# Six of eight output-projection weight blocks loaded before the first program block ends, and the last square root taken ahead of its gelus

## The chip, the cores and the metric

The kernel runs on one core of one Trainium2 chip. The metric is the device time of one execution in microseconds (us). Engine names below are those of the profile: PE is TensorE, PEld its weight loads, DVE VectorE, ACT ScalarE, POOL GpSimd, SP the sync engine, which here only waits on semaphores and issues DMAs ("SPq" rows).

## The reference, cut to what matters

One layer over a sequence of 2048 tokens, width 1024, all float32. `mod` is a conditioning vector cut in six.

```python
hn = modulate(rmsnorm(x, norm1_g), sh1, sc1)
y  = rglru_mixer(hn, ...)              # @ w_out at its end
x  = x + g1 * y
hn = modulate(rmsnorm(x, norm2_g), sh2, sc2)
x  = x + g2 * grouped_moe(hn, ...)     # top 2 of 16 experts
return rmsnorm(x, final_norm_g)

def rglru_mixer(h, ...):
    u = h @ w_in                       # gate half, x half
    x_br = causal_dwconv(x_half)
    r, i = sigmoid(x_br @ wa + ba), sigmoid(x_br @ wx + bx)    # per head
    log_a = -8 * r * softplus(-lam);  a = exp(log_a)
    b = sqrt(-expm1(2 * log_a)) * (i * x_br)
    hs = scan(a, b)                    # hs[t] = a[t] * hs[t-1] + b[t]
    return (hs * gelu(gate_half)) @ w_out
```

## The kernel before, in words

The program has two large blocks in which all five engines run side by side, ordered by semaphores; a block ends for all engines together, and the second starts after that.

**Block one, `norm_and_lru` (lines 61 to 723).** It norms and transposes `x`, and then goes through the 8 channel groups of 128 channels (`channels`, line 137). Each group is worked in two halves of 1024 tokens (`hh` counts the 16 halves), and each half in two pieces of 512. PE projects the x half, then the gate half (`project`, lines 674 to 676; each product is three matmuls, high times high, low times high and high times low parts), and adds the two small gate matmuls of the piece (`gates`, lines 690 to 692). `g_mm` counts finished gate projections: 32 at the end. ACT and DVE finish a half one half late. For half `hh` that is, on ACT: `gates_out` (tanh, lines 293 and 296), `decay` (tanh into T, exp into A, square of A into M, lines 304 to 311; the square waits until the store of half `hh`-1's result has landed, since that leaves from M too), `gelus` (line 318) and `root` (square root of T into M, line 322). On DVE: `root_arg` (line 536, T from M and T, sets `m_ready`, for which `root` waits), `scan_input` (line 541, waits for the root), `scan` (line 547), the carry (line 550), and `finish` (line 522: M times the gelus' GE). SP then stores M to `y_scratch` in DRAM (`store_y`, line 160). In the loop, other work stands between these steps. After the last group there is none: ACT runs `gates_out`, `decay`, `gelus`, `root` in this order (end of `body`), DVE `gated_input`, `root_arg`, `scan_input`, `scan`, `finish`, and SP, after its loop, `store_y` of the last half, `store_mod` (a 2 KB store, then a wait for its landing), and waits for all stores. With that the block ends. Halves are counted from 0, so the last is half 15; the store of half 14 (`store_y(7, 0)`) is the last thing in SP's loop, and behind it SP waits for half 15.

A kernel instruction that waits has the wait on itself: `wait_ge` goes onto the next instruction of its engine, which is a `nop` where one stands between (`gates_out`, line 293) and the ACTIVATE itself where none does (`gelus`, `root`). [...]

**Block two** runs `out_and_route` (the output projection, the residual, the second norm, the routing of tokens) and then `experts`. Its data: `b_ring` (eight slots of 128 x 1024 float32 at byte 132928 of each partition; at first they hold the eight 128-row blocks of `w_out` as loaded, later the normed tokens), `wo_hi` and `wo_lo` (high and low parts of `w_out`), `b_yt` (two slots for token tiles of `y_scratch`). In block one the bytes from 132928 on hold the raw, high and low input weights of `project` and 768 bytes of the raw gate weights.

The order at its start is written out by hand, engine by engine:
- SP (`out_sync`, lines 821 to 860): `y` tile 0, the eight weight blocks (line 835), `x` tile 0, `y` tile 1, `g1row`, three loads `mod_cols` with 4-byte elements (line 841), router weights and bias, `x` tile 1, the rows `sh2`, `sc2`, `g2row` (line 847) and the `norm2_g` row (line 848, into `b_hT`), the fill of the record table, then `y` and `x` tiles 2 to 15 two by two, `y` tile `it` waiting for `ylo` of `it`-2.
- ACT (`out_scalar`): high part of `y` tile 0 (line 866), high parts of the eight weight blocks (line 894, each waiting for its pair's loads), high part of `y` tile 1, then per tile squares, evacuation and so on.
- DVE (`out_vector`): low part of `y` tile 0 (line 928), low parts of the eight blocks (line 1024), low part of `y` tile 1, the columns and the router's weights (lines 1027 to 1032, after the `mod_cols` and router loads), `sc2` (line 1034, after all four row loads), and then per tile `gate` (lines 936 and 939), routing arithmetic, `low`, `scale`.
- PE (`out_tensor`): tile 0 block by block, 48 matmuls, each block after its low part (lines 1210 to 1212); a small sum (line 1241, after line 1030); then per tile one half, the turn of the tile before (line 1220, after line 939), half of the other half, the logits (line 1228), the rest.

Of the kernel before, what the change touches and what calls it, by code (L numbers as in the profile page):

```python
# [4 lines left out]
F32 = mybir.dt.float32  # L5
F32R = mybir.dt.float32r
I32 = mybir.dt.int32
ALU = mybir.AluOpType
# [4 lines left out]
P = 128  # L13
# [19 lines left out]
LESS = 3  # L33
SKIP = 1 << 17
RING = 8


def at_least(it, k):
# [19 lines left out]
        step(s)  # L58


def norm_and_lru(nc, sem, cst, io, cond, y_dram, mod_dram, slots):


    ctx = ExitStack()
    with ctx:
# [62 lines left out]
        msum, bias_in, mrow_ready = sem("mod_sum"), sem("mod_bias_in"), sem("mod_row_ready")  # L128
        pad_filled = sem("pad_filled")

        w_v = io["lru_w_in"][0].rearrange("(k p) n -> p k n", p=P)
        OFF = {"g": 0, "x": D}
        y_v = y_dram.rearrange("t p j n -> p j t n")
# [5 lines left out]
        def channels(eng, body):  # L139

            body(0, False)
            with eng.Fori(1, KD - 1) as j:
                body(j, False)
            body(KD - 1, True)

        @block.sync
        def _(sp):
# [9 lines left out]
            def store_y(j, h):  # L157
                sp.wait_ge(y_ready, 2 * j + h + 1)
                sp.nop(nofuse=True)
                sp.dma_start(y_v[:, ds(j, 1), h * TH:(h + 1) * TH, :].rearrange("p o t n -> p (o t) n"),  # L160
                             M[:].rearrange("p (t n) -> p t n", n=P)).then_inc(y_out, 16)
# [52 lines left out]
            for it in range(XR, NT):  # L214
                load_tile(it)
            channels(sp, body)
            store_y(KD - 1, 1)
            store_mod(KD - 1)
            sp.wait_ge(y_out, 16 * 2 * KD)
# [3 lines left out]
        def _(act):  # L223
# [75 lines left out]
            def decay(hh, j, first):  # L299
                act.wait_ge(tr_ready, (hh + 1) * NH)  # L300
                if not first:
                    act.wait_ge(scan_ready, hh)
                act.nop(nofuse=True)
                nc.scalar.activation(T[:], TR[:], ACT.Tanh, scale=dec[:, 0, ds(j, 1)], bias=dec[:, 0, ds(j, 1)])
                act.nop(nofuse=True)
                nc.scalar.activation(A[:], TR[:], ACT.Exp, scale=dec[:, 1, ds(j, 1)], bias=dec[:, 1, ds(j, 1)])\
                    .then_inc(a_ready, 1)
                act.wait_ge(a_ready, hh + 1)
                if not first:
                    act.wait_ge(y_out, 16 * hh)  # L310
                nc.scalar.activation(M[:], A[:], ACT.Square).then_inc(sq_ready, 1)
# [8 lines left out]
            def root(hh):  # L320
                act.wait_ge(m_ready, hh + 1)
                nc.scalar.activation(M[:], T[:], ACT.Sqrt, scale=0.25).then_inc(root_ready, 1)
# [29 lines left out]
            def body(j, last):  # L352
                begins = not at_least(j, 1)
                for h in range(2):
                    hh = 2 * j + h
                    c = hh * NH
                    before = not (begins and h == 0)
                    jp = j if h == 1 else j - 1
                    if h == 0 and not begins:
                        act.wait_ge(g_mm, 4 * j)  # L360
                        convert("g", j)
                    if before:
                        gates_out(c - 1, 1, jp)
                    if h == 0 and not begins:
                        act.wait_ge(gw_in, 32 * (j + 1))
                        act.wait_ge(gate_mm, 4 * j)
                        nc.scalar.activation(gwh[:], gw[:], ACT.Copy).then_inc(gw_hi_done, 1)
                    if before:
                        decay(hh - 1, jp, begins and h == 1)
                        gelus(hh - 1, begins and h == 1)  # L370
                    branch(j, hh, 0, begins, last)
                    halo(c, 0, False)
                    if begins and h == 0:
                        evacuate(14)
                        evacuate(15)
                    if before:
                        root(hh - 1)
                    high_xb(c, 0)
                    branch(j, hh, 1, begins, last)
                    if not (last and h == 1):  # L380
                        halo(c + 1, 1, h == 1)
                    if begins and h == 0:
                        finish_group(2)
                    if h == 1 and not last:
                        convert("x", j + 1)
                    if h == 0 and begins:
                        act.wait_ge(s_b, 13)
                    if before:
                        act.wait_ge(b_ready, hh)
                    gates_out(c, 0, j)  # L390
                    high_xb(c + 1, 1)
                    if begins and h == 0:
                        finish_group(3)
                if last:
                    gates_out(4 * KD - 1, 1, j)
                    decay(2 * KD - 1, j, False)
                    gelus(2 * KD - 1, False)
                    root(2 * KD - 1)
            channels(act, body)

        @block.vector
# [245 lines left out]
        def _(pe):  # L647
# [31 lines left out]
            def body(j, last):  # L679
# [21 lines left out]
                for h in range(2):  # L701
# [16 lines left out]
                    for n in range(NH):  # L718
# [2 lines left out]
                        project("g", pg[n], (h * NH + n) * NB).then_inc(g_mm, 1)  # L721
                        gates(h, n)
            channels(pe, body)


DOWN = KD * 2 * FE
# [24 lines left out]
def out_and_route(nc, ctx, sem, cst, io, dr, tab, w, g2row):  # L751


    if True:
# [3 lines left out]
        at = -(-nc.sbuf_base // 32) * 32  # L758
        ring = sb("b_ring", [P, RING, D])
        wr = hn = ring  # L760
        x2 = sb("x2", [P, RING, D])
        w["over"] = lambda name, shape, slot, d=F32, skip=0: nc.alloc_sbuf_tensor_at(name, shape, d, offset=at + 4 * (slot * D + skip))
        g1row, sh2, gy, hT = w["g1row"], w["sh2"], w["gy"], w["hT"]
        gain, sc2 = hT, sb("sc2", [P, D])
# [33 lines left out]
        CONSTS = 12  # L798
        w.update(nhalf=nhalf, consts=consts, CONSTS=CONSTS)
        filled, g1_in, rows_in, cols_in = sem("rec_filled"), sem("g1_in"), sem("b_rows_in"), sem("b_cols_in")  # L800
        wr_in = [sem(f"wr_in{k}") for k in range(KD // 2)]
        wo_h, wo_l = sem("wo_h"), sem("wo_l")
        y_in = [sem("by_in0"), sem("by_in1")]
        x_in = [sem(f"bx_in{u}") for u in range(RING // 2)]
# [16 lines left out]
        def out_sync(sp):  # L821
# [9 lines left out]
                    sp.wait_ge(filled, 16)  # L831
                sp.dma_start(x2[:, it % RING], io["x"][0, it * P:(it + 1) * P, :]).then_inc(x_in[it % (RING // 2)], 16)
            load_y(0)
            for k in range(KD):
                sp.dma_start(wr[:, k], w_v[k]).then_inc(wr_in[k // 2], 16)
            load_x(0)
            load_y(1)
# [22 lines left out]
        def out_scalar(act):  # L860
# [26 lines left out]
            def high_w(q):  # L887
                act.wait_ge(w["in"][q], 16 * QLOADS[q])
                dst = w["hi"][:, QAT[q]:QAT[q + 1]] if q < NQ - 1 else w["dn"][:, 0:WE - DOWN]
                nc.scalar.activation(dst, w["raw"][q][:], ACT.Copy).then_inc(w["hi_done"], 1)  # L890
            high(0)
            for k in range(KD):
                act.wait_ge(wr_in[k // 2], 32)
                nc.scalar.activation(wo_hi[:, k], wr[:, k], ACT.Copy).then_inc(wo_h, 1)
            high(1)
            for s in range(1, NT + 1):
                if s + 1 < NT:
# [15 lines left out]
        def out_vector(dve):  # L913
# [107 lines left out]
            low(0)  # L1021
            for k in range(KD):
                dve.wait_ge(wo_h, k + 1)
                v.tensor_tensor(wo_lo[:, k], wr[:, k], wo_hi[:, k].bitcast(F32), ALU.subtract).then_inc(wo_l, 1)  # L1024
            low(1)
            dve.wait_ge(cols_in, 16 * 5)
            v.scalar_tensor_tensor(cols[:, 1], cols[:, 1], 1.0, cols[:, 2], ALU.add, ALU.mult).then_inc(cols_ready, 1)
# [683 lines left out]
def build(nc, io, out):  # L1711
    ctx = ExitStack()
    with ctx:
# [11 lines left out]
        with nc.Block() as block:  # L1725
            @block.gpsimd
            def _(pool):
# [4 lines left out]
                nc.gpsimd.affine_select(out=cst["ident"][:], in_=cst["ident"][:], compare_op=ALU.not_equal, fill=1.0,  # L1732
                                        base=0, pattern=[[-1, P]], channel_multiplier=1).then_inc(made, 1)
                pool.wait_ge(made, 3)
        norm_and_lru(nc, sem, cst, io, cond, y_dram, mod_dram, (dr["h"], dr["x2"]))
        g2row = sb("g2row", [P, D])
        tab = {"blocks_less": sb("t_blocks_less", [P, 1], I32)}
        for n in ("expert", "convert"):
            tab[n] = sb("t_" + n, [P, MAXB], I32)
        tab["row0"] = sb("t_row0", [P, MAXB + 1], I32)  # L1740
        w = {"raw": [sb(f"w_raw{q}", [P, QAT[q + 1] - QAT[q]]) for q in range(2)], "in": [sem(f"raw_in{q}") for q in range(NQ)],
             "hi_done": sem("w_hi_done"), "lo_done": [sem("w_lo_done0"), sem("w_lo_done1")]}
        for n in ("hi", "lo"):
            at = -(-nc.sbuf_base // 32) * 32
# [60 lines left out]
```

## Time and profile before

| | us |
|---|---|
| median of three executions | 1262.69 (1257.14 to 1269.31) |
| the profiled execution, its own time | 1262.1 |
| its span, from the first to the last instruction | 1260.4 |
| PE busy in the span | 1093.1 (87%) |
| DVE, ACT, POOL busy | 768.6, 650.0, 611.9 |

The span is what the trace's rows are counted in (us from its start); 1.7 us of the execution lie around it. Block one is the stretch to about 513.5 us, block two the rest.

### The profile page before, as it was taken

Reading aid. Unit: us, or ns where it says so; the run is one execution under the profiler, and the core shown is the slowest. Engines: PE = TensorE matmul, PEld = TensorE weight load, DVE = VectorE, ACT = ScalarE, POOL = GpSimd, SP = SyncE. Lnnn points to the kernel's source line nnn. Section 1 sums busy time; section 2 is a strip of 40 time slices with the busy share of each in tenths; the row PEclk is TensorE's granted clock in tenths of the full one; section 3 lists DMA queues with packets and bytes.
Section 4 is the critical chain, followed back from the end, with each engine's and each line's share of the span. In section 5 each row is a group of like instructions: output and inputs, shape, how many; then the busy total and the mean of one; then the engine's idle time right before and its main releaser. Section 6 shows DMA issues by size and latency. Waiting matters only on the chain. (4 is left out here: it accounts for less than half of the span.)

```text
span 1260.4 us, 18928 instructions
## 1 busy us (share of the span) xinstructions
PE 1093.1 (87%) x4857; PEld 850.4 (67%) x4858; DVE 768.6 (61%) x1198; ACT 650.0 (52%) x900; POOL 611.9 (49%) x665
## 2 busy tenths in 40 slices
PE   2797999999999997379999992599799999999991
PEld 2686788888888885368888871476466666766660
DVE  3477866667657664536677778356456655656541
ACT  3988766776677666322222212255556655555541
POOL 0061726637447340022567767146555655666553
PEclk9788999999999999689999995699999999999996
DMA  9550334433343312661445627857687887776751
GB/s 362 194 193 29 107 102 135 154 117 121 118 156 118 117 51 83 220 231 69 152 179 189 234 118 267 271 191 252 222 297 245 288 299 245 261 250 231 246 168 51
DMA packets 130871, 231.00 MB, mean 183 GB/s; under 512 B 24104, under 2 KB 91776, under 8 KB 129296
## 3 DMA queue, kind: packets, MB, share of 16 engines
q1 hardware_dynamic: 88976, 118.15, 28.2%
q0 software_dynamic: 23632, 62.49, 13.5%
q10 hardware_dynamic: 18224, 49.90, 11.6%
q8 instruction: 18, 0.29, 0.1%
q14 instruction: 21, 0.17, 0.1%
HBM read 175.87 MB, written 91.31 MB: 212 GB/s over the span
## 5 line engine op out<-in xcount | busy, mean ns | idle before, releaser
L1687 PE MATMUL po<-w_dn,e_ah 128*128 (+1 forms) x312 | 147.1, 616 | 16.9 <-issue 8.9
L1666 PE MATMUL pl<-w_hi,e_xh 128*128 (+1 forms) x312 | 140.9, 452 | 11.8 <-DVE e_xl L1577 6.3
L1210 PE MATMUL po<-wo_hi,b_yh 128*128 128x512 f32 x256 | 105.0, 410 | 28.0 <-DVE wo_lo L1024 28.0
L1668 PE MATMUL pl<-w_hi,e_xl 128*128 (+1 forms) x312 | 124.7, 400 | 0.0
L1667 PE MATMUL pl<-w_lo,e_xh 128*128 (+1 forms) x312 | 124.0, 397 | 0.0
L558 DVE SCALAR_TENSOR_TENSOR XB<-xu,v_cols,XB 128x512 f32<-128x512 f32 x96 | 90.1, 939 | 43.2 <-ACT XB L336 39.5
L1687 PEld LDWEIGHTS po<-w_dn,e_ah 128*128 128x128 f32 x312 | 57.9, 195 | 80.0 <-issue 80.0
L1377 POOL TENSOR_TENSOR e_ob<-e_obs,e_fg 128x1024 f32<-128x1024 f32 x38 | 91.1, 2397 | 32.2 <-ACT e_obs L1495 32.2
L674 PE MATMUL pg<-hT_hi,wg_hi 128*128 128x512 f32 x256 | 103.1, 403 | 0.0
L1211 PE MATMUL po<-wo_lo,b_yh 128*128 128x512 f32 x256 | 101.6, 397 | 0.0
L1212 PE MATMUL po<-wo_hi,b_yl 128*128 128x512 f32 x256 | 101.6, 397 | 0.0
L674 PE MATMUL px<-hT_hi,wx_hi 128*128 128x512 f32 x256 | 100.4, 392 | 0.4 <-DVE hT_lo L451 0.4
L676 PE MATMUL px<-hT_hi,wx_lo 128*128 128x512 f32 x256 | 100.2, 391 | 0.0
L675 PE MATMUL px<-hT_lo,wx_hi 128*128 128x512 f32 x256 | 100.1, 391 | 0.0
L676 PE MATMUL pg<-hT_hi,wg_lo 128*128 128x512 f32 x256 | 100.1, 391 | 0.0
L675 PE MATMUL pg<-hT_lo,wg_hi 128*128 128x512 f32 x256 | 99.9, 390 | 0.0
L632 POOL TENSOR_SCALAR mtmp<-stg,cond 128x512 f32<-128x512 f32 x56 | 86.3, 1541 | 8.7 <-POOL macc L634 4.4
L634 POOL TENSOR_TENSOR macc<-macc,mtmp 128x512 f32<-128x512 f32 x56 | 85.9, 1534 | 4.7
L628 POOL TENSOR_SCALAR macc<-stg,cond 128x512 f32<-128x512 f32 x8 | 11.6, 1448 | 151.4 <-PE n_pt L699 147.6
L1666 PEld LDWEIGHTS pl<-w_hi,e_xh 128*128 128x128 f32 x312 | 60.2, 193 | 35.4 <-issue 25.3
L1504 ACT ACTIVATE e_sq<-e_ab 128x1025 f32<-128x1025 f32 x38 | 40.2, 1058 | 84.6 <-DVE e_ab L1593 79.9
L1471 ACT ACTIVATE e_xh<-b_pt 128x512 fp32r<-128x512 f32 x78 | 42.3, 596 | 72.9 <-issue 43.5
(287 smaller groups left out, 2637.4 us busy)
## 6 DMA issues: line engine op xcount, KB each, us to landing
e_xg<-hn_slots ACTq DMA_DIRECT2D x40, 512.0 KB, 5.4
e_xa<-x_slots ACTq DMA_DIRECT2D x38, 512.0 KB, 3.8
stg<-in_ada_w_dram POOLq DMA_DIRECT2D x32, 512.0 KB, 4.2
w_raw<-in_moe_w_down_dram SPq DMA_DIRECT2D x16, 1024.0 KB, 7.3
w_raw<-in_moe_w_gate_dram SPq DMA_DIRECT2D x32, 384.0 KB, 4.3
w_raw<-in_moe_w_up_dram SPq DMA_DIRECT2D x32, 384.0 KB, 5.7
n_ada<-in_ada_w_dram ACTq DMA_DIRECT2D x4, 2048.0 KB, 18.4
hn_slots<-in_x_dram SPq DMA_DIRECT2D x16, 512.0 KB, 5.4
```

The costliest lines, as they stand in the source:

```text
L558: nc.vector.scalar_tensor_tensor(xb, xu[:, n, w:w + NB], cw[:, w, ds(j, 1)], xb, ALU.mult, ALU.add).then_inc(done, 1)
L674: nc.tensor.matmul(dst[:], whi[br][:, k], hT_hi[:, k, cols], start=(k == 0), stop=False)
L675: nc.tensor.matmul(dst[:], whi[br][:, k], hT_lo[:, k, cols], start=False, stop=False)
L676: last = nc.tensor.matmul(dst[:], wlo[br][:, k], hT_hi[:, k, cols], start=False, stop=(k == KD - 1))
L1210: nc.tensor.matmul(po[u][:, hcols], yh[u][:, tok], wo_hi[:, k, hcols], start=(k == 0), stop=False)
L1211: nc.tensor.matmul(po[u][:, hcols], yh[u][:, tok], wo_lo[:, k, hcols], start=False, stop=False)
L1212: last = nc.tensor.matmul(po[u][:, hcols], yl[u][:, tok], wo_hi[:, k, hcols], start=False, stop=(k == KD - 1))
L1377: nc.gpsimd.tensor_tensor(ob[:], obs[:], fg[:], ALU.mult).then_inc(out_ready, 1)
L1666: nc.tensor.matmul(gu[:], xh[:, tok], hi, start=(k == 0), stop=False)
L1667: nc.tensor.matmul(gu[:], xh[:, tok], lo, start=False, stop=False)
L1668: last = nc.tensor.matmul(gu[:], xl[:, tok], hi, start=False, stop=(k == KD - 1))
L1687: last = nc.tensor.matmul(dst, ah[:, k * P:(k + 1) * P], rows, start=(k == 0), stop=(k == KF - 1))
```

## The change

Six of the eight loads of `w_out` are issued by SP in block one, after its channel loop, as soon as `g_mm` is 32, and ahead of the last half's store; their destination is the same bytes that the ring has in block two. Block two issues the other two. In the last half ACT takes `root` ahead of `gelus`. In block two ACT converts weight blocks 0, 1 and 2 first, then `y` tile 0, then blocks 3 to 7. DVE's order stays, it reads the blocks where they lie.

```diff
-def norm_and_lru(nc, sem, cst, io, cond, y_dram, mod_dram, slots):
+RING_AT, EARLY = 132928, 6
+def norm_and_lru(nc, sem, cst, io, cond, y_dram, mod_dram, slots, wr_in):
...
+        wr = nc.alloc_sbuf_tensor_at("w_out_raw", [P, EARLY, D], F32, offset=RING_AT)
...
             channels(sp, body)
+            wo_v = io["lru_w_out"][0].rearrange("(k p) n -> k p n", p=P)
+            sp.wait_ge(g_mm, 4 * KD)
+            for k in range(EARLY):
+                sp.dma_start(wr[:, k], wo_v[k]).then_inc(wr_in[k // 2], 16)
             store_y(KD - 1, 1)
             store_mod(KD - 1)
...
                     gates_out(4 * KD - 1, 1, j)
                     decay(2 * KD - 1, j, False)
+                    root(2 * KD - 1)
                     gelus(2 * KD - 1, False)
-                    root(2 * KD - 1)
...
             load_y(0)
-            for k in range(KD):
+            for k in range(EARLY, KD):
                 sp.dma_start(wr[:, k], w_v[k]).then_inc(wr_in[k // 2], 16)
...
-            high(0)
             for k in range(KD):
+                if k == 3:
+                    high(0)
                 act.wait_ge(wr_in[k // 2], 32)
-                nc.scalar.activation(wo_hi[:, k], wr[:, k], ACT.Copy).then_inc(wo_h, 1)
+                nc.scalar.activation(wo_hi[:, k], wo_raw(k), ACT.Copy).then_inc(wo_h, 1)
...
-                v.tensor_tensor(wo_lo[:, k], wr[:, k], wo_hi[:, k].bitcast(F32), ALU.subtract).then_inc(wo_l, 1)
+                v.tensor_tensor(wo_lo[:, k], wo_raw(k), wo_hi[:, k].bitcast(F32), ALU.subtract).then_inc(wo_l, 1)
```

`wo_raw(k)` is the early tensor for `k` under 6 and the ring slot else. The four `wr_in` semaphores (one for each pair of blocks) are made ahead of block one and shared.

## Rows read from the trace of the kernel before

**Rows 1.** Stretches: length, busy PE, PEld, DVE, ACT, POOL, then PEclk, DMA share, GB/s

```profile
494.00:510.00 16.00, 1.25 (x6) 0.67 (x4) 7.41 (x6) 9.29 (x10) 0.00 (x0) 0.65 0.11 33
...
549.00:780.00 231.00, 211.29 (x1111) 180.77 (x1109) 155.99 (x468) 55.95 (x74) 139.62 (x166) 0.94 0.45 163
```

**Rows 2.** Timeline of PE: start, duration, engine, line, instruction, idle before it

```profile
523.21 0.76 PE L1210 MATMUL po<-wo_hi,b_yh 128*128 128x512 f32 x1 [27.96 <-DVE wo_lo L1024]
...
535.39 0.39 PE L1212 MATMUL po<-wo_hi,b_yl 128*128 128x512 f32 x1
...
548.38 1.97 PE L1220 MATMUL b_pt<-ident,x 128*128 128x128 f32 x8 [4.77 <-DVE x L939]
```

**Rows 3.** Timeline of ACT, the end of block one

```profile
488.44 1.28 ACT L293 ACT_TABLE_LOAD   x1 [5.76 <-PE n_pt L692]
...
498.90 1.06 ACT L311 ACTIVATE M<-A 128x1024 f32<-128x1024 f32 x1
499.98 1.28 ACT L318 ACT_TABLE_LOAD   x1
501.27 1.08 ACT L318 ACTIVATE GE<-pg 128x512 f32<-128x512 f32 x2
502.37 1.28 ACT L322 ACT_TABLE_LOAD   x1
503.67 1.06 ACT L322 ACTIVATE M<-T 128x1024 f32<-128x1024 f32 x1
```

**Rows 4.** Timeline of DVE, the end of block one

```profile
499.99 1.23 DVE L536 SCALAR_TENSOR_TENSOR T<-M,T 128x1024 f32<-128x1024 f32 x1 [2.12 <-ACT M L311]
504.75 1.23 DVE L541 TENSOR_TENSOR T<-TI,M 128x1024 f32<-128x1024 f32 x1 [3.54 <-ACT M L322]
506.01 2.35 DVE L547 TENSOR_TENSOR_SCAN M<-A,carry,T 128x1024 f32<-128x1024 f32 x1
...
508.59 1.23 DVE L522 TENSOR_TENSOR M<-M,GE 128x1024 f32<-128x1024 f32 x1
```

**Rows 5.** Timeline of SP's DMA issues over the seam (xN: issues merged into one row)

```profile
493.45 16.83 SPq L160 DMA_DIRECT2D y_scratch<-M  x2
...
513.59 0.36 SPq L825 DMA_DIRECT2D b_yt<-y_scratch  x1
514.00 4.99 SPq L835 DMA_DIRECT2D b_ring<-in_lru_w_out_dram  x8
...
520.63 8.24 SPq L841 DMA_DIRECT2D mod_cols<-mod_scratch  x2
528.91 4.19 SPq L841 DMA_DIRECT2D mod_cols<-in_norm_g_dram  x1
...
533.77 0.58 SPq L844 DMA_DIRECT2D router_b<-in_router_b_dram  x1
...
536.29 0.74 SPq L848 DMA_DIRECT2D b_hT<-in_norm_g_dram  x1
```

**Rows 6.** Timeline of ACT, the start of block two

```profile
517.26 1.06 ACT L866 ACTIVATE b_yh<-b_yt 128x1024 fp32r<-128x1024 f32 x1 [12.54 <-DMA b_yt<-y_scratch]
520.75 2.00 ACT L894 ACTIVATE wo_hi<-b_ring 128x1024 fp32r<-128x1024 f32 x2 [2.43 <-DMA b_ring<-in_lru_w_out_dram]
523.30 2.00 ACT L894 ACTIVATE wo_hi<-b_ring 128x1024 fp32r<-128x1024 f32 x2 [0.54 <-DMA b_ring<-in_lru_w_out_dram]
```

**Rows 7.** Timeline of DVE, the start of block two

```profile
518.35 1.23 DVE L928 TENSOR_TENSOR b_yl<-b_yt,b_yh 128x1024 fp32r<-128x1024 f32 x1 [8.54 <-ACT b_yh L866]
521.84 2.36 DVE L1024 TENSOR_TENSOR wo_lo<-b_ring,wo_hi 128x1024 fp32r<-128x1024 f32 x2 [2.26 <-ACT wo_hi L894]
...
536.72 0.17 DVE L1027 SCALAR_TENSOR_TENSOR mod_cols<-mod_cols 128x8 f32<-128x8 f32 x1 [2.36 <-DMA router_b<-in_router_b_dram]
...
544.37 1.23 DVE L1034 SCALAR_TENSOR_TENSOR sc<-sc,b_hT 128x1024 f32<-128x1024 f32 x1 [6.55 <-DMA b_hT<-in_norm_g_dram]
```

**Rows 8.** Bytes moved in 40 equal slices, 500 to 513 us (the last store of block one)

```profile
GB/s 0 0 0 0 0 0 0 0 0 0 0 0 0 0 0 0 0 0 0 0 0 0 0 0 0 0 0 0 0 0 0 0 0 187 290 290 290 290 265 8
```

More of the change, by code:

```diff
@@ L723, in _ @@
             channels(pe, body)
+        return wr
 DOWN = KD * 2 * FE
@@ L760, in out_and_route @@
         wr = hn = ring
+        wo_raw = lambda k: (w["wr"] if k < EARLY else wr)[:, k]
         x2 = sb("x2", [P, RING, D])
+        assert at == RING_AT, at
         w["over"] = lambda name, shape, slot, d=F32, skip=0: nc.alloc_sbuf_tensor_at(name, shape, d, offset=at + 4 * (slot * D + skip))
@@ L800, in out_and_route @@
         filled, g1_in, rows_in, cols_in = sem("rec_filled"), sem("g1_in"), sem("b_rows_in"), sem("b_cols_in")
-        wr_in = [sem(f"wr_in{k}") for k in range(KD // 2)]
+        wr_in = w["wr_in"]
         wo_h, wo_l = sem("wo_h"), sem("wo_l")
@@ L1734, in _ @@
                 pool.wait_ge(made, 3)
-        norm_and_lru(nc, sem, cst, io, cond, y_dram, mod_dram, (dr["h"], dr["x2"]))
+        wr_in = [sem(f"wr_in{k}") for k in range(KD // 2)]
+        wr = norm_and_lru(nc, sem, cst, io, cond, y_dram, mod_dram, (dr["h"], dr["x2"]), wr_in)
         g2row = sb("g2row", [P, D])
@@ L1740, in build @@
         tab["row0"] = sb("t_row0", [P, MAXB + 1], I32)
-        w = {"raw": [sb(f"w_raw{q}", [P, QAT[q + 1] - QAT[q]]) for q in range(2)], "in": [sem(f"raw_in{q}") for q in range(NQ)],
+        w = {"wr_in": wr_in, "wr": wr, "raw": [sb(f"w_raw{q}", [P, QAT[q + 1] - QAT[q]]) for q in range(2)], "in": [sem(f"raw_in{q}") for q in range(NQ)],
              "hi_done": sem("w_hi_done"), "lo_done": [sem("w_lo_done0"), sem("w_lo_done1")]}
```

## The prediction

> **What bounds the kernel now.** I read the busy time by stretches first. PE is the bound: it is at work 87% of the span, and in block two's loop 211.3 of 231 us [rows 1]. So a change pays by what it takes out of PE's holes. The change touches one hole, the seam between the blocks: from 494 to 510 us PE does 1.25 us of work at a mean clock of 0.65 [rows 1], and its first matmul of block two begins at 523.21 after 27.96 us of idling [rows 2]. Then I read the timelines of the engines over the seam, one by one, to find what ends last. There are three stretches in a row.
>
> First, the tail of block one. Nothing is left beside it. ACT ends the square at 499.96, loads gelu's table (1.28), runs two gelus to 502.35, loads sqrt's table (1.28) and takes the root from 503.67 to 504.73 [rows 3]. DVE had the root's argument ready at 501.22 and sits until 504.75; then come the product, the scan, and the product with the gelus, which ends at 509.82 [rows 4]. SP stores it, and block two's first DMA goes out at 513.59 [rows 5]. The reader should see that DVE needs the root first and the gelus only at 508.59, while ACT makes the gelus first.
>
> Second, the loading of `w_out`. `y` tile 0 is asked for at 513.59 and ACT starts on it at 517.26, 3.67 us later [rows 5, 6]. The weight pairs start conversion at 520.75 and 523.30, 2.55 us apart [rows 6]: 1 MB in 2.55 us is some 410 GB/s, so here the transfers set the pace. PE starts at 523.21 and works through tile 0 until 535.78, 12.57 us [rows 2].
>
> Third, SP's chain of issues. The eight weight issues take 4.99 us, 0.62 each. The three loads with 4-byte elements take 12.43 us of SP's time between them, 4.1 to 4.2 each [rows 5]. Only behind them can the router's bias go out (533.77) and the `norm2_g` row (536.29) [rows 5]. DVE waits for the first until 536.72 and for the second until 544.37 [rows 7]. What hangs on that is `sc2`, `gate` and the turn: PE idles 4.77 us until 548.38 [rows 2]. So the last releaser in the seam is the issue of the `norm2_g` row, and every us by which SP reaches it earlier is a us for PE, until PE's own tile 0 and first half of tile 1 become later than it.
>
> **The change part by part.**
>
> *The root ahead of the gelus.* The count of table loads stays two. After the change the table load that stands first in line is sqrt's. If it carries no wait it runs from 499.98 to 501.26, as gelu's does now [rows 3], and the root's argument is there at 501.22 [rows 4]. The root then starts at about 501.28 where it started at 503.67: 2.39 us earlier [rows 3]. In the other case the load waits for the argument too, begins at 501.25, and the root at 502.54: 1.13 us earlier. The row at 488.44, a load that began only when PE was done [rows 3], looks like the second case, but there the wait stands on a nop ahead of the load; here it is on the ACTIVATE. I take 2.39 and keep 1.13 for the range. The gelus move behind the root: root to 502.34, table load and gelus 1.28 + 1.08 to 504.7. DVE needs them after product, scan and carry, at 508.59 less 2.39, so 506.2 [rows 4]; 1.5 us of cover. Everything to the end of block one moves with DVE: SP's second store, then the landing. Gain 2.39, block two starting at 511.2.
>
> [...]
>
> *Six loads in block one.* They wait for the last projection, which ends at about 493.9, and SP has by then just issued the store of half 14 (493.45) [rows 5]; six issues of 0.62 end at 497.7. The 3 MB need 6 x 1.28 = 7.7 us at the pace of the pairs [rows 6]; with the store in front and a latency like that of `y` tile 0 they are in by about 504. In the stretch from 494 to 510 the DMA engines are at 0.11 [rows 1]. SP next wants to store at about 507.5, 9.8 us after its last issue, and the queue is empty by then. Cost in block one: nothing, on that cover. What could suffer is the store of half 14, which ACT's square at 498.90 waits for [rows 3]. An upper bound stands among the rivals; the nearest row is `y` tile 0 in block two, which has eight weight loads right behind it and is used 3.67 us after its issue [rows 5, 6]. At that latency half 14's store lands by 497.1, ahead of 498.90. I take zero.
>
> *Block two.* Times now from SP's first issue, S. Before, the `norm2_g` row's issue stood at S + 22.70 [rows 5]; six issues less make it 6 x 0.62 = 3.74 earlier, S + 18.96. The 4-byte loads keep their 12.43 us: all three cost the same, although the transfers queued ahead of each were very different, so I read it as the price of the issue. The row loads' latency also stays, 544.37 - 536.29 = 8.08 [rows 5, 7]: five 512 KB transfers in a row at 1.28. DVE gets it at S + 27.04, and the turn, 4.01 us behind that in the trace (548.38 - 544.37) [rows 2, 7], stands at S + 31.05.
>
> Is PE ready by then? ACT converts blocks 0 to 2, which are there, in 3.0 us and so is free before `y` tile 0 lands: the new order costs nothing. High part S + 3.67 to 4.73, low part to 5.99, low part of block 0 (2.36 / 2) to 7.2 [rows 6, 7]. PE starts there instead of at S + 9.62. DVE gives a block each 1.18, while PE takes 12.57 / 8 = 1.57 on average [rows 2, 7], so PE is not held again and ends tile 0 at S + 19.8. The two blocks still loaded in block two are asked for at S + 0.4 to 1.7, behind `y` tile 0 alone, and are in by about S + 6.3, needed at S + 7.8. The router's part on DVE starts at S + 23.13 - 3.74 = 19.4 [rows 5, 7], about when PE ends tile 0. PE then has some 5.7 us of tile 1, to S + 26.2, and waits again, for 4.8 us, for the turn at S + 31.05. So PE's own 2.4 us earlier start is not what counts; the 3.74 of SP's queue is. Gain 3.74. From here on the loop waits for nothing but itself (PE busy 91% [rows 1]) and all later work moves as a piece. PE has been idle long in both kernels, so its clock comes back as before.
>
> *Sum*, against the profiled execution (1262.1, of which 1260.4 span): -2.39 - 3.74 = -6.13, so 1256.0. The shown median, 1262.69, is 0.6 higher than that execution; on it the forecast is 1256.6.
>
> **The rivals.**
>
> *The table load waits too* (1.13 + 3.74 = 4.9): 1257.8. For it: the row at 488.44. Against it: the nop there.
>
> *Only the tail moves.* If the row loads land no earlier, because the 4-byte packets' real work on the DMA engines and not their issue is the limit, 2.39 is left: 1260.3. Against it: 0.6 us issues all around, three equal 4.1 us ones.
>
> *The 4-byte loads were held by the backlog.* Before, they are issued while 6 MB stand ahead of them; now some 3 MB. If they issued in 0.6 like their neighbours, the chain would drop another 3 x 3.5 = 10.5 us and PE itself would become the bound at S + 26.2 where the turn stood at S + 31.05: another 4.8, together -10.9: 1251.8. Against it: a backlog would have made the first wait longest, and they are equal [rows 5].
>
> *Slower: the loads share the queue with the store of half 14.* The place is ACT's square at 498.90. If the seven transfers, 3.67 MB, ran interleaved at the pace at which block one's stores move (290 GB/s [rows 8]) they would take 12.7 us and the store would land at about 507 instead of before 498.9: +8.1, against the 6.1 won, so +2.0: 1264.7. It decides from a landing at 505.0 on. Against it: `y` tile 0 lands undisturbed ahead of eight loads. [...] No row here has a store with loads behind it.
>
> **How the numbers follow.** Forecast 0.60; table load waits 0.14; only the tail 0.10; backlog 0.08; slower 0.08. The first three lie between 1256.6 and 1260.3. The three times shown for one kernel are 12 us apart, so I add some 4 us each way: 1250.5 to 1263.0, which takes in the backlog case (1251.8) and leaves out the slower one and the edges. What a measurement of this kernel can tell from no change is about 1%, 12.6 us; no case but one comes near it. Faster by over 1%: 0.06 (the backlog case with luck); slower by over 1%: 0.03; within 1%: 0.91.
>
> **What would show it.** In the profile after: the ACT_TABLE_LOAD of the last root right behind the square and the root at 501.3, DVE's product some 0.1 behind its end, block two's first DMA near 511.2; six weight issues from 494 on with their bytes before 505 and the square still at 498.9; PE's first matmul of block two 7.2 us after SP's first issue; the three 4-byte loads at the old 4.1 us each; the turn 31.05 us after S, still waiting for DVE's residual, with a PE hole of about 4.8 us before it. The turn, 548.38 before, should stand at 542.3. I am wrong if the square moves, if the issues of the 4-byte loads change, or if PE's hole ahead of the turn is gone; and if the seam gives 6 us but the span doesn't, then block two's loop is not the rigid piece I take it for.

## The result, and the profile after

The changed kernel takes 1242.93 us (median of 4, 1239.62 to 1249.71) beside 1259.91 for the kernel before in the same comparison: ratio 0.9885, interval 0.9844 to 0.9926 (an estimate over all executions; the two medians alone stand at 0.9865). Run again with six executions, it gave 0.9897, 0.9858 to 0.9936 (1245.47 beside 1257.56). So it is faster by about 1.1%, some 13 us (1.0 to 1.15% by the two estimates); the forecast was 6.1. The profiled execution has a span of 1242.8 us (its own time 1244.47).

To read the seam without the scatter of the rest I use one stretch in all kernels, the **seam time**: from the start of the last tanh of the gates on ACT (495.35 before, 491.78 after) to the start of the gate of tile 1 on DVE (559.21 before, 543.41 after). It is 63.86 us before and 51.63 after. Only the six early issues begin ahead of it, by 1.4 us. In the table and from here on S is the moment of SP's first issue of block two. The 12.23 us fall into these parts:

| part of the seam | before | after | won | forecast |
|---|---|---|---|---|
| tanh to SP's first issue of block two (S) | 18.24 | 15.82 | 2.42 | 2.39 |
| S to the first 4-byte load | 7.04 | 3.21 | 3.83 | 3.74 |
| first 4-byte load to the `norm2_g` row | 15.66 | 11.89 | 3.77 | 0 |
| that issue to the turn of tile 0 | 12.09 | 12.26 | -0.17 | 0 |
| turn to the gate of tile 1 | 10.83 | 8.45 | 2.38 | 0 |

The timeline of SP's issues, after (start, duration, instruction), answers to [rows 5]:

```profile
490.34 3.77 SPq L222 DMA_DIRECT2D w_out_raw<-in_lru_w_out_dram  x6
...
507.60 0.34 SPq L834 DMA_DIRECT2D b_yt<-y_scratch  x1
507.99 0.90 SPq L844 DMA_DIRECT2D b_ring<-in_lru_w_out_dram  x2
...
510.81 4.08 SPq L850 DMA_DIRECT2D mod_cols<-mod_scratch  x2
514.94 3.44 SPq L850 DMA_DIRECT2D mod_cols<-in_norm_g_dram  x1
518.42 1.72 SPq L852 DMA_DIRECT2D router_w<-in_router_w_dram  x1
...
522.70 0.74 SPq L857 DMA_DIRECT2D b_hT<-in_norm_g_dram  x1
```

The six early issues are done at 494.1, long before SP has anything else to do. The surprise is in the 4-byte loads: the first two now take 4.08 us of SP together where they took 8.24, the third 3.44 instead of 4.19 [rows 5]. (The router's weights behind them took 0.58 before and 1.72 now; part of the holding has moved there.)

The rows of the timeline merge two issues ("x2"). The view of that source line gives them singly, as minimum, median and maximum in ns, with the first and the last start; first the kernel before, then the changed one:

```profile
L841 SPq DMA_DIRECT2D mod_cols<-mod_scratch x2: 477/4099/7721, 520.6 to 521.1; - x2
```

```profile
L850 SPq DMA_DIRECT2D mod_cols<-mod_scratch x2: 444/2020/3595, 510.8 to 511.3; - x2
```

The second starts 0.5 us after the first, so the first is the short one. The three loads took 0.48, 7.72 and 4.19 us before, and 0.44, 3.60 and 3.44 after. They never cost the same: the first goes out like any other issue, and nearly all of the shortening, 4.1 us, is in the second.

The timeline of ACT, after, answers to [rows 3]:

```profile
495.33 1.06 ACT L317 ACTIVATE M<-A 128x1024 f32<-128x1024 f32 x1
496.40 1.28 ACT L328 ACT_TABLE_LOAD   x1
497.70 1.06 ACT L328 ACTIVATE M<-T 128x1024 f32<-128x1024 f32 x1
498.77 1.28 ACT L324 ACT_TABLE_LOAD   x1
```

The table load stands right behind the square and runs while DVE makes the root's argument; the root starts 5.92 us after the tanh instead of 8.32. The square is where it was, 3.55 us after the tanh in both, so half 14's store was not held up.

The timeline of DVE, after, answers to [rows 4, 7]:

```profile
498.79 1.22 DVE L547 TENSOR_TENSOR T<-TI,M 128x1024 f32<-128x1024 f32 x1 [1.14 <-ACT M L328]
...
502.62 1.22 DVE L528 TENSOR_TENSOR M<-M,GE 128x1024 f32<-128x1024 f32 x1
...
530.95 1.23 DVE L1044 SCALAR_TENSOR_TENSOR sc<-sc,b_hT 128x1024 f32<-128x1024 f32 x1 [6.19 <-DMA b_hT<-in_norm_g_dram]
...
543.41 1.23 DVE L946 TENSOR_TENSOR b_gy<-po,b_g1row 128x1024 f32<-128x1024 f32 x1 [3.99 <-PE po L1222]
```

DVE still waits for the `norm2_g` row, which is used 8.25 us after its issue as before (8.08). And the timeline of PE, after, answers to [rows 2]:

```profile
514.80 0.77 PE L1220 MATMUL po<-wo_hi,b_yh 128*128 128x512 f32 x1 [23.12 <-DVE wo_lo L1034]
...
534.96 1.10 PE L1230 MATMUL b_pt<-ident,x 128*128 128x128 f32 x8 [0.76 <-DVE x L949]
```

PE starts at S + 7.20, to the hundredth as forecast. The hole ahead of the turn is 0.76 us instead of 4.77, and the turn itself takes 1.10 us instead of 1.97. The two stretches of 5 us from the turn on, first of the kernel before, then of the changed one (length, busy PE, PEld, DVE, ACT, POOL, then the granted clock, DMA share, GB/s):

```profile
548.30:553.30 5.00, 4.92 (x16) 4.25 (x17) 2.44 (x3) 2.17 (x3) 1.93 (x6) 0.50 0.81 309
```

```profile
534.90:539.90 5.00, 4.94 (x33) 4.45 (x33) 2.42 (x2) 2.18 (x3) 1.94 (x6) 1.00 0.78 295
```

PE is busy all the time in both, but at 0.50 it gets 16 matmuls done and at 1.00 it gets 33. Before, the clock behind the hole was at its lower level, 0.50; two experiments below show that the hole is the cause.

### The profile page after: what moved, and what is told of

Same layout as the page of the kernel before. It is cut to its first block and busy times, and to the rows that moved or that the text cites. A ratio compares the mean times of both kernels' runs of the same rounds, so it can differ in the third digit from the quotient of the medians.

```text
span 1242.8 us, 18928 instructions
## 1 busy us (share of the span) xinstructions
PE 1089.0 (88%) x4857; PEld 847.8 (68%) x4858; DVE 766.1 (62%) x1198; ACT 649.0 (52%) x900; POOL 606.3 (49%) x665
## 5 line engine op out<-in xcount | busy, mean ns | idle before, releaser
L1697 PE MATMUL po<-w_dn,e_ah 128*128 (+1 forms) x312 | 146.8, 615 | 18.2 <-issue 12.6
L634 POOL TENSOR_SCALAR macc<-stg,cond 128x512 f32<-128x512 f32 x8 | 11.1, 1386 | 151.9 <-PE n_pt L705 148.4
```

Of the source, the lines that this page charges most:

```text
L1697: last = nc.tensor.matmul(dst, ah[:, k * P:(k + 1) * P], rows, start=(k == 0), stop=(k == KF - 1))
```

## The experiments

All kernels and what their seams came to. "Outside" is the span less the seam time. Five of them (4-byte loads first, hole filled, late row, two blocks early, y tile first) were executed only once, so of these I read the seam alone. The changed kernel's seam came out at 51.63 and 51.15, so I read nothing into a difference of half a us.

| kernel | seam | hole before the turn | turn to gate | span | outside |
|---|---|---|---|---|---|
| before | 63.86 | 4.77 | 10.83 | 1260.4 | 1196.5 |
| changed | 51.63 | 0.76 | 8.45 | 1242.8 | 1191.2 |
| changed, again | 51.15 | 0.61 | 8.46 | 1245.8 | 1194.7 |
| root alone | 61.44 | 4.66 | 11.14 | 1249.9 | 1188.5 |
| loads alone | 53.44 | none | 8.40 | 1248.6 | 1195.2 |
| 4-byte loads first (on before) | 59.36 | 3.26 | 8.47 | 1257.2 | 1197.8 |
| hole filled (on before) | 62.02 | 0.91 | 8.46 | 1258.6 | 1196.6 |
| late row (on changed) | 56.55 | 3.72 | 11.02 | 1245.0 | 1188.5 |
| two blocks early | 57.97 | 4.89 | 10.00 | 1250.9 | 1192.9 |
| y tile first | 51.14 | none | 8.46 | 1242.0 | 1190.9 |
| small loads first | 51.14 | 0.85 | 8.47 | 1247.8 | 1196.7 |
| warm-up | 50.75 | 1.26 | 8.46 | 1243.6 | 1192.9 |
| small first, 36 warm-ups | 51.73 | none | 8.41 | 1246.4 | 1194.7 |
| rows and warm-up | 49.19 | none | 8.37 | 1244.5 | 1195.3 |

**The root alone.** The kernel before, with this in the last half:

```diff
-                    gelus(2 * KD - 1, False)
                     root(2 * KD - 1)
+                    gelus(2 * KD - 1, False)
```

> The kernel before with only the last root put ahead of its gelus. Seam time is the time from the start of the last tanh of the gates (ACT, into TR) to the start of the gate of tile 1 (DVE, into b_gy): 63.86 us before, 51.63 after. Theory: the table load runs beside DVE's argument, so the seam gets 2.4 us shorter and nothing else changes: first DMA of block two 15.8 us after that tanh (18.24 before), seam 61.5, the 4-byte loads still 4.1 us of SP each, PE idle 4.8 us before the turn, time ratio about 0.998. Rival (the table load waits for the argument): seam 62.7.

Seam 61.44: 2.42 shorter, S 15.85 us after the tanh. The 4-byte loads of this kernel, in the timeline of SP's issues:

```profile
514.85 8.04 SPq L841 DMA_DIRECT2D mod_cols<-mod_scratch  x2
522.93 3.78 SPq L841 DMA_DIRECT2D mod_cols<-in_norm_g_dram  x1
```

So the root gives its 2.4 us and touches nothing behind it. In whole times: 0.9988, 0.9955 to 1.0021, which holds 0.998 and no change alike.

**The loads alone.** The changed kernel with gelus and root exchanged back:

```diff
-                    root(2 * KD - 1)
                     gelus(2 * KD - 1, False)
+                    root(2 * KD - 1)
```

> The changed kernel with gelus and root in the old order, so only the early loads and ACT's new order in block two. Theory: the two parts add: seam 51.63 + 2.4 = 54.0 us (63.86 before), with the 4-byte loads at 4.1 us for two and 3.4 for the third, and the clock at full speed over the turn. Rival (the long gain came from an interplay of both parts, or was chance): the seam is nearer to 63.86 - 3.74 = 60.1. Time ratio about 0.992 by the theory.

Seam 53.44, ratio 0.9947 (0.9916 to 0.9977). The loads give 10.42, the root 2.42, together 12.84 where both together gave 12.23 and 12.71. They add. (In whole time the seam's 10.42 us would be a ratio of 0.992, which is at the very edge of the interval.) The 4-byte loads behave as in the changed kernel, so it is the early loads that shorten them:

```profile
514.63 3.99 SPq L850 DMA_DIRECT2D mod_cols<-mod_scratch  x2
518.66 3.44 SPq L850 DMA_DIRECT2D mod_cols<-in_norm_g_dram  x1
```

**The 4-byte loads ahead of the weights.** The kernel before with SP's order changed:

```diff
             load_y(0)
+            (the three loads into cols)
             for k in range(KD):
                 sp.dma_start(wr[:, k], w_v[k]).then_inc(wr_in[k // 2], 16)
...
-            (the three loads into cols)
```

> The kernel before with the three 4-byte loads issued right behind y tile 0, ahead of the eight weight loads, when hardly anything is queued ahead. Theory (their issue is stretched by the transfers queued ahead of them): some 2.0 us of SP each, 6.1 for the three. Rival (4.1 us is the price of 1024 elements, as the prediction read it): 12.4 for the three. The weights come later by that time, so the seam as a whole is longer by some us in the rival's case.

The timeline of SP's issues in this kernel:

```profile
511.80 1.05 SPq L836 DMA_DIRECT2D mod_cols<-mod_scratch  x2
512.89 1.74 SPq L836 DMA_DIRECT2D mod_cols<-in_norm_g_dram  x1
514.68 4.02 SPq L839 DMA_DIRECT2D b_ring<-in_lru_w_out_dram  x8
...
520.83 7.15 SPq L844 DMA_DIRECT2D router_b<-in_router_b_dram  x1
```

And the two merged ones singly:

```profile
L836 SPq DMA_DIRECT2D mod_cols<-mod_scratch x2: 428/502/577, 511.8 to 512.3; - x2
```

This goes beyond the theory's 2.0. With only `y` tile 0 ahead, the first two 4-byte loads take 0.43 and 0.58 us of SP, like any other issue, and the third 1.74. The second took 7.72 behind the weights. And the router's bias, 0.58 us in the kernel before, takes 7.15 here, behind three 4-byte loads, the router's weights and twelve transfers of 512 KB. So I read the time of an issue as a holding of SP by what is queued ahead, whichever instruction comes then (7.15 us at this 8 KB load); the elements of the instruction itself are not the price (0.58 and 7.72 us for the same second load).

Most of the holding has only moved, though: SP reaches the `norm2_g` row at S + 19.81 instead of S + 22.70, 2.9 us earlier and not 9.6. The weights came later here and PE began 1.1 us later (28.94 us after the tanh). The seam is 4.5 us shorter than before by an exchange of lines alone: the turn comes 2.1 us earlier, and the stretch from turn to gate is 2.4 us shorter since the hole ahead of the turn is 3.26 us and the clock stays up, at 1.00 (next experiments).

**PE's hole filled.** The kernel before with work for PE that nobody uses:

```diff
                 main(s, 0, range(KD))
+                if s == 1:
+                    for _ in range(18):
+                        nc.tensor.matmul(pt[:, 0:NB], yh[1][:, 0:P], wo_hi[:, 0, 0:NB], start=True, stop=True)
```

> The kernel before with 18 extra matmuls whose result nobody uses in PE's hole ahead of the turn of tile 0. Theory: the hole of 4.8 us costs more than itself, since PE's clock falls in it; with the hole filled the turn still starts at the same place, 53.0 us after the last tanh, but the next stretch to the gate of tile 1 takes 8.4 us instead of 10.83, so seam 61.5 instead of 63.86. Rival (the shorter stretch in the changed kernel has another cause): 10.8, seam 63.9.

PE's timeline and then DVE's gate of tile 1:

```profile
541.30 4.24 PE L1250 MATMUL b_pt<-wo_hi,b_yh 128*128 128x512 f32 x18
546.46 1.09 PE L1220 MATMUL b_pt<-ident,x 128*128 128x128 f32 x8 [0.91 <-DVE x L939]
```

```profile
554.92 1.23 DVE L936 TENSOR_TENSOR b_gy<-po,b_g1row 128x1024 f32<-128x1024 f32 x1 [4.01 <-PE po L1212]
```

From turn to gate 8.46 us instead of 10.83, with nothing but useless matmuls added. So the hole of 4.8 us cost 2.4 us beyond itself. (The turn came 0.5 us later, 53.56, by the rows' landing; hence the seam 62.02.)

**The hole opened again.** The changed kernel with the `norm2_g` row asked for behind the fill and tile 2's loads:

```diff
-            sp.dma_start(gain[:], io["norm2_g"][0].partition_broadcast(P)).then_inc(rows_in, 16)
...
                 load_y(it)
                 load_x(it)
+                if it == 2:
+                    sp.dma_start(gain[:], io["norm2_g"][0].partition_broadcast(P)).then_inc(rows_in, 16)
```

> The changed kernel with the norm2_g row asked for three transfers later (behind the fill and tile 2's loads), which opens PE's hole ahead of the turn again. Theory (the clock is a part of the gain of its own): the turn comes some 3.8 us later, and the stretch from the turn to the gate of tile 1 takes 10.8 us again instead of 8.45, so the seam is 51.63 + 3.8 + 2.4 = 57.8 us. Rival (the clock has no part): 8.45 stays, seam 55.4.

PE's timeline, and the stretch of 5 us from the turn:

```profile
541.23 1.97 PE L1231 MATMUL b_pt<-ident,x 128*128 128x128 f32 x8 [3.72 <-DVE x L950]
```

```profile
541.00:546.00 5.00, 4.77 (x16) 4.10 (x17) 2.60 (x3) 2.17 (x3) 1.77 (x6) 0.50 0.51 181
```

The clock is at 0.50 again and the stretch behind the turn 11.02 us. The turn itself came only 2.35 us later, not 3.8: the row was asked for 0.87 us later (S + 15.97) and used 9.74 us after that instead of 8.25. I had counted three transfers at full pace on top; why it was less is open. The clock's part is shown from both sides: a hole filled on the kernel before, a hole opened on the changed one.

**Two blocks early instead of six.**

```diff
-RING_AT, EARLY = 132928, 6
+RING_AT, EARLY = 132928, 2
...
-                if k == 3:
+                if k == 2:
                     high(0)
```

> The changed kernel with two blocks asked for early instead of six, six in block two. Theory (SP is held at the 4-byte loads by what is queued ahead): with four more transfers ahead of them the first two take between 4.1 us (four fewer) and 8.2 (two more) together, some 6.5 to 8, and the third nearly 4; the hole of PE is back at some us, and the seam is 57 to 60. Rival (the issue has a fixed price and the changed kernel's was chance): 8.2 and 4.2, seam 51.63 + 4 x 0.62 + 4 = 58 as well; here the issue times decide.

The issues of this kernel:

```profile
511.51 3.08 SPq L844 DMA_DIRECT2D b_ring<-in_lru_w_out_dram  x6
...
516.23 7.87 SPq L850 DMA_DIRECT2D mod_cols<-mod_scratch  x2
524.15 3.71 SPq L850 DMA_DIRECT2D mod_cols<-in_norm_g_dram  x1
```

```profile
L850 SPq DMA_DIRECT2D mod_cols<-mod_scratch x2: 700/3914/7129, 516.2 to 517.0; - x2
```

The seam, 57.97, is as both theories had it, and the durations alone don't decide either: 7.87 and 3.71 are close to the 8.04 and 3.78 of the root alone, which has all eight weights ahead. What decides is when SP is through with the second 4-byte load. That is S + 15.28 before, with twelve large transfers ahead of it, S + 12.98 here with ten, and S + 7.29 in the changed kernel with six. Each transfer fewer brings SP 1.15 to 1.42 us forward, 1.33 on average. A weight's issue takes 0.62 and its transfer 1.28 (half of the pairs' 2.55 us [rows 6]), so SP goes by the pace of the transfers. The rival's fixed issue times would have given 0.62 each. That it is the draining of the queue which lets SP go on is read from this pace; the queue itself is in no row.

**ACT's new order undone.** The changed kernel with `high(0)` first again:

```diff
-                if k == 3:
+                if k == 0:
                     high(0)
```

> The changed kernel with ACT's old order in block two (y tile 0 first, then all eight blocks). Theory: ACT gets the first weight block's high part at S + 5.7 where DVE needs it at S + 6.0, so PE still starts at S + 7.2 and the seam stays 51.6 within 0.3. Rival (the new order is a part of the gain): PE starts 1 us or more later.

Seam 51.14, PE's start 23.04 us after the tanh (23.02 in the changed kernel). The new order on ACT gains nothing here; it is cover only, as the prediction had it.

**Further along the same way.** Since SP's queue was the bound, the small loads can go ahead of `y` tile 1, `x` tile 0 and the g1 row too:

```diff
             for k in range(EARLY, KD):
                 sp.dma_start(wr[:, k], w_v[k]).then_inc(wr_in[k // 2], 16)
-            load_x(0)
-            load_y(1)
-            (the g1 row)
             (the three loads into cols, router weights and bias)
+            load_y(1)
+            load_x(0)
+            (the g1 row)
             load_x(1)
```

> The changed kernel with the three 4-byte loads and the router's two put right behind y tile 0 and the two weight blocks, ahead of y tile 1, x tile 0 and the g1 row. Theory: the 4-byte loads take some 3 us of SP together, SP reaches the norm2_g row about S + 10 instead of S + 15.1, the row lands about S + 18, and PE's own work (12.6 to 13.5 us for tile 0, 5.7 for half of tile 1) becomes the bound, so the turn moves only from S + 27.4 to about S + 26.5 and the seam from 51.63 to about 50.8. Rival (the price is in the elements): 7.5 us or more for the three, turn unchanged.

```profile
512.79 1.19 SPq L847 DMA_DIRECT2D mod_cols<-mod_scratch  x2
514.02 4.35 SPq L847 DMA_DIRECT2D mod_cols<-in_norm_g_dram  x1
```

```profile
L847 SPq DMA_DIRECT2D mod_cols<-mod_scratch x2: 434/574/713, 512.8 to 513.3; - x2
```

Seam 51.14 against 50.8 expected, and 51.15 for the changed kernel in its second profile: no gain. The three took 5.54 us of SP, not 3, and DVE still waited for the row. The third alone took 4.35, more than in the changed kernel, with only three large transfers but two 4-byte loads ahead. So I read the 4-byte loads as a part of what holds the issues behind them: in all these kernels every issue of the seam that held SP for over 2 us stood behind at least one of them. No gain beyond the changed kernel in whole time: 0.9898 (0.9864 to 0.9931).

PE starts block two at its lower clock. In the changed kernel it runs 5.5 us at 0.50 from 514.80 on, and tile 0 takes 13.5 us (before: 3.0 us at 0.50, and 12.6 us). So I added small matmuls to raise the clock ahead of it:

```diff
+            for _ in range(20):
+                nc.tensor.matmul(pt[:, 0:P], cst["ones"][:], cst["ident"][:], start=True, stop=True)
             pe.wait_ge(ylo, 1)
             main(0, None, range(KD)).then_inc(mm, 1)
```

> The changed kernel with 20 small matmuls whose result nobody uses at the start of PE's block two (36 took 11.0 us in an earlier run, so 20 take some 6). Theory: PE does tile 0 in 11 us instead of 13.5, but the turn waits for DVE and the norm2_g row at S + 27.4 as before, so PE's hole ahead of the turn grows from 0.76 to some 3.3 us and the clock falls again in it: turn unchanged, the stretch behind it 10 to 10.8 us instead of 8.45, seam 53 to 54, that is slower than the changed kernel by 2. Rival (3 us don't lower the clock): seam 51.6.

This went another way than I wrote. PE's timeline (each of these float32 matmuls has two records, so 20 stand as x40):

```profile
507.74 7.19 PE L1248 MATMUL b_pt<-ident,ones 128*128 128x128 f32 x40 [15.96 <-PEq L66]
516.08 0.47 PE L1220 MATMUL po<-wo_hi,b_yh 128*128 128x512 f32 x1 [1.14 <-DVE wo_lo L1034]
...
534.17 1.09 PE L1230 MATMUL b_pt<-ident,x 128*128 128x128 f32 x8 [1.26 <-DVE x L949]
```

Tile 0 ran at the full clock (1.00) in 11.0 us, but it began 1.2 us later, because `y` tile 0 landed later in this run, and the rows landed a little earlier; the hole was 1.26 us and the clock stayed. Seam 50.75, where I expected 53 to 54. The whole time, 0.9956 (0.9911 to 1.0), shows no gain over the changed kernel; what it shows of a loss is less than its interval.

The two together, `range(36)` for the matmuls and SP's order with the small loads first:

> The small loads first as in the other kernel, and 36 small matmuls whose result nobody uses at the start of PE's block two. Theory: PE's clock is up when the first weight block is ready, so tile 0 takes 11 to 11.5 us instead of 13.5; with the rows in early nothing else is late, so the turn is at about S + 24.2 and the seam 48.4 us. Rival (DVE's low parts or the extra matmuls themselves hold tile 0): 50 or more.

```profile
509.17 11.01 PE L1248 MATMUL b_pt<-ident,ones 128*128 128x128 f32 x72 [15.96 <-PEq L66]
519.93 0.48 PE L1220 MATMUL po<-wo_hi,b_yh 128*128 128x512 f32 x1
```

PE began 26.63 us after the tanh instead of 23.02. Of these 3.6 us some 1.5 are `y` tile 0, which landed late again, and some 2.1 the extra matmuls: they lasted 11.0 us, while DVE had the first block's low part ready at about 517.8; seam 51.73, ratio 0.9905 (0.9875 to 0.9935). The rival won. Last, 20 of them, the rows early and the g2 row on a semaphore of its own:

```diff
             (the three loads into cols, router weights and bias)
             load_y(1)
-            load_x(0)
-            (the g1 row)
-            load_x(1)
-            for dst, q in ((sh2, 1), (sc2, 2), (g2row, 3)):
+            for dst, q in ((sc2, 2), (sh2, 1)):
                 sp.dma_start(dst[:], ...).then_inc(rows_in, 16)
             sp.dma_start(gain[:], ...).then_inc(rows_in, 16)
+            (the g1 row)
+            load_x(0)
+            load_x(1)
+            sp.dma_start(g2row[:], ...).then_inc(g2_in, 16)
...
-            dve.wait_ge(rows_in, 16 * 4)
+            dve.wait_ge(rows_in, 16 * 3)
...
+            dve.wait_ge(g2_in, 16)
             gate(NT - 1)
```

> The same 20 matmuls, and SP's order changed so that the rows are in early as well: behind y tile 0 and two weight blocks the 4-byte loads and the router's, y tile 1, three rows, the g1 row, x tiles 0 and 1, and the g2 row last with a semaphore of its own. Theory: nothing but PE is late; tile 0 from S + 7.2 in 11.0 us, 0.3, half of tile 1 in 5.7: the turn at S + 24.2 with no hole, clock kept, seam 48.4 us against 51.63 for the changed kernel. Rival (a wait that I don't see, or y tile 0 landing late beside the small packets): 50 or more.

```profile
519.37 0.47 PE L1223 MATMUL po<-wo_hi,b_yh 128*128 128x512 f32 x1 [1.25 <-DVE wo_lo L1036]
...
536.06 1.03 PE L1233 MATMUL b_pt<-ident,x 128*128 128x128 f32 x8
```

The turn follows PE's own work without a hole, 24.99 us after S, and the seam is 49.19: the shortest of all, 2.4 us under the changed kernel, 0.8 over the forecast, while `y` tile 0 was 1.1 us late. The whole time, 0.9897 (0.9872 to 0.9923), can't be told from the changed kernel's.

**The changed kernel again**, with more executions:

> The changed kernel once more, unaltered, with more runs of both. Theory (the change acts in the seam alone, 12.2 us of 1258): ratio 0.990, seam 51.6 within 0.6, and what lies outside the seam between 1188 and 1198 us as in all profiles so far. Rival (the medians of the first runs, 17 us apart, were right and some gain lies outside the seam): 0.9865.

Ratio 0.9897, seam 51.15, outside 1194.7. The seam's gain accounts for it: 12.2 to 12.7 us of 1258 is a ratio of 0.990. The outside column accounts for the wider gap of the first medians: over all 14 profiles it goes from 1188.5 to 1197.8 us, with no relation to the edits, and the first pair of profiles happened to differ there by 5.3 us, which made a span 17.6 us shorter out of a seam 12.2 shorter.

## Why the prediction was wrong

**Right.** The root: 2.39 forecast, 2.42 in the changed kernel and in the root alone; the table load ran ahead of the wait. The load began 0.01 us after the square's end and the root 0.02 us after the load's end. Up to the first 4-byte load the six issues gave 3.83 where 3.74 was forecast. No cost in block one: the square did not move, so the slower rival fell. PE's start at S + 7.2 was exact, the row's latency held within 0.2 us, and ACT's new order was cover.

**Wrong, the step that failed.** "The 4-byte loads keep their 12.43 us: all three cost the same, although the transfers queued ahead of each were very different, so I read it as the price of the issue." They took 7.52 in the changed kernel, and 2.8 us where almost nothing was ahead. The premise was a misread row: 8.24 us for two merged issues was taken as 4.1 each, but they were 0.48 and 7.72, and the third 4.19. With that, the argument against the backlog rival ("they are equal") falls too. The way from the first of them to the `norm2_g` row shrank by 3.77 us: 4.1 in the second load, 0.75 in the third, less 1.14 that moved to the router's weights.

In the terms of the sum: six loads fewer were priced at their issue, 6 x 0.62 = 3.74. But SP came forward by 1.33 us for each transfer fewer, and so they were worth about their transfer, 6 x 1.28 = 7.7; the row's issue came 7.60 us earlier (S + 15.10 instead of S + 22.70). I had the mechanism as a rival at 0.08, with the issues of the 4-byte loads at 0.6 and PE's own work as the bound, 10.9 us in all. The holding did not vanish, it shrank by two fifths; that 10.9 is near the seam's 12.23 is chance, since the clock's share is not in it.

**Wrong, a second step.** The text spoke of PE's clock only at the start of block two ("comes back as before"), and had a hole of 4.8 us ahead of the turn before and after. It took no account of what the hole did. In the kernel before, the clock was at 0.50 for 5 us behind it [rows 2: a turn of 1.97 us, 1.10 now]. The turn came 3.7 us earlier than the forecast's S + 31.05, and PE was ready at S + 26.6 where 26.2 was forecast (tile 0 took 13.5 us, at the lower clock, 0.50, for 5.5 us, instead of 12.6 with 3.0; the wait for the router's part fell away). So the hole was 0.76 us instead of 4.85, the clock stayed at 1.00, and 2.38 us came on top. 2.42 + 3.83 + 3.77 - 0.17 + 2.38 = 12.23. Why PE's clock took 5.5 us to rise at the start of block two, and 3.0 before, is open.

**The chances.** The forecast's range of 1250.5 to 1263.0 was laid about a single sum with the scatter added, and around a median of 1262.69 from three executions; with 11 to 19 executions the kernel before is at 1257.6 to 1258.8. It gave 0.91 to a result within 1% and 0.06 to faster by more; the measured 1.0 to 1.15% lie just beyond that edge, with intervals that reach to both sides of it.

## What to carry to other kernels

Time that an engine spends in issuing a DMA need not be the price of that DMA (the second 4-byte load took SP 0.58 to 8.31 us by its place): look at the same form of issue with less queued ahead, or move it, before it enters a sum as fixed. Take merged rows apart first: an average of 4.1 us hid one issue of 0.5 and one of 7.7. Here a load taken out from ahead of the held issue was worth 1.33 us, about its transfer (1.28) and not its issue (0.62). The change of order moved the holding to another issue (7.15 us at the router's bias); such a change pays if the load that somebody waits for stands ahead of it. And where a forecast shortens a hole of PE, ask whether the clock falls in that hole: the one of 4.77 us cost 2.4 us beyond its length.

## What the runs showed of the hardware

- The first 4-byte load (1024 elements) took SP 0.43 to 0.70 us in 13 of the 14 kernels (1.57 in the last, rows and warm-up), whether one large transfer stood ahead or twelve. The second took 0.58 with one 512 KB transfer and a 4-byte load ahead, 0.58 to 1.13 with three, 2.75 to 4.10 with six, 7.1 with ten and 7.6 to 8.3 with twelve. An 8 KB load took 0.58 or 7.15 us by its place. How many transfers or elements it takes to hold an issue was not measured.
- PE's clock stayed at its full level (1.00) over holes of 0.61, 0.76, 0.85, 0.91, 1.26 and 3.26 us ahead of the turn (behind each the turn took 1.09 or 1.10 us, and turn to gate 8.45 to 8.47), and was at its lower one (0.50 as the turn began) behind holes of 3.72, 4.66, 4.77 and 4.89 us (a turn of 1.97, and turn to gate 10.0 to 11.1). What it depends on besides was not tried.
- The table load of the last root, whose wait is on the ACTIVATE itself, ran ahead of that wait: in the changed kernel from 496.40 to 497.68, while DVE made the root's argument until 497.64, and in the root alone from 496.32 to 497.60, with DVE until 497.57. These 1.28 us lay beside another engine's work. The one ahead of the tanh of `gates_out`, where the wait is on a `nop`, began only after 5.76 us of idling for PE (at 488.44 before, at 484.87 after).
- In block one of the kernel before, ACT has 16 table loads of 1.28 us at each of three lines, the first tanh of `gates_out` (L293), the gelu (L318) and the root (L322), one for each half; none stands at the tanh, the exp and the square of `decay` (L304, L306, L311).
- `y` tile 0, asked for first, was used 3.6 us after S in the changed kernel and 4.7 to 5.3 in the three kernels with warm-up matmuls. Why was not tried.
